# A three-branch mixer in seven-product form: the branch outputs join it, two of them ahead of the gates

## The chip, the cores and the metric

One core of a Trainium2 chip runs the whole program. The metric is device time in microseconds (us); single instructions are given in us or ns. TensorE is PE, VectorE DVE, ScalarE ACT, GpSimd POOL, and SP issues the loads of weights.

## The reference

Two blocks run one after the other, float32 throughout. The change is in the mixer of the first, which has two layers. Layer 0 works on 768 token columns (512 of `x` and 256 of the context), layer 1 on 512.

```python
def mixer_merge(p, attn, w_attn_o, gmlp_norm_g, gmlp_ws, gmlp_bs, w_gmlp_o,
                conv_w, conv_b, conv_norm_g, conv_norm_b, w_conv_o, w_out):
    a_out = attn @ w_attn_o
    gu = jax.nn.gelu(p[..., GU_OFF:GV_OFF])
    gv = rms_norm(jax.nn.gelu(p[..., GV_OFF:CG_OFF]), gmlp_norm_g)
    g_out = chunk_spatial_gate(gu, gv, gmlp_ws, gmlp_bs) @ w_gmlp_o
    c_out = conformer_conv(p[..., CG_OFF:GATE_OFF], conv_w, conv_b, conv_norm_g, conv_norm_b, w_conv_o)
    gates = jax.nn.sigmoid(p[..., GATE_OFF:])
    ga = gates[..., :D_MODEL]
    gg = gates[..., D_MODEL:2 * D_MODEL]
    gc = gates[..., 2 * D_MODEL:]
    return (ga * a_out + gg * g_out + gc * c_out) @ w_out
```

`conformer_conv` takes 2048 columns of `p`, multiplies one half by the sigmoid of the other, runs a depthwise convolution of 31 taps along the tokens, normalises over the 1024 channels (mean, then variance), applies SiLU and multiplies by `w_conv_o`. `p` is the normalised input times `w_in`.

## The kernel before

Everything in the mixer lies channel-major: eight tiles of 128 channels on the partitions, tokens along the columns. Weights come in blocks of 1024 x 512 (2 MB) into a ring of two slots. SP issues the loads in a fixed order, each when the block two before it is used up. Every engine runs its own list in the order of the program, and semaphores tie the lists together; the order is written by hand in five functions called `mixing`.

**Units.** The part of `w_in` that makes the two halves of the convolution's input and the three gates is multiplied in *units*. A unit makes two channel tiles for all tokens by Strassen's seven products in Winograd's arrangement: the 1024 x 256 weights are cut into quarters a11, a12, a21, a22, the right side (1024 channels by 2h tokens, h = 384 in layer 0 and 256 in layer 1) into b11 to b22. Seven products of four matmuls each (`multiply`, L2490; 128 x 128 weights by h columns) take the place of eight. DVE makes three sums of the weights and one difference in place (`weight_sums`, L2939), two units ahead. The three differences of the right side are made once, during attention (L2762 to L2768). ACT moves partial products from PSUM to scratch in `x` (`opened`, `second`, `third`, `fourth`, `closed`), DVE adds them up (`first_sum`, `second_sum`, `third_sum`), ACT takes sigmoids (`finished`). A unit's seventh product (`close`) is issued after the next unit's first. Units alternate between PSUM banks 0 to 2 and 3 to 5.

**Plain tiles.** The three branch outputs (gmlp, attention, convolution; `outs`, L2529) are made by plain products, 8 channel tiles each: `product` (L2361) has 8 k-steps, each with a matmul of 512 columns and in layer 0 one of 256. ACT moves a tile to `branch`, POOL multiplies it by its gate and adds it to `acc` (L2004 to L2007).

The order on PE in both layers is: units 0 to 9 (0, 1, 4, 5 sigmoid half, 2, 3, 6, 7 linear half of the convolution's input, from 8 on gates), four plain tiles, units 10 and 11, four tiles, 12 and 13, four tiles, 14 and 15, four tiles, unit 16, then the mean over channels (`over_channels`, L2552: ones times the sum of the 8 tiles), units 17 and 18, the variance, unit 19, and after SiLU the eight tiles of the convolution's branch. Then `token_major` (L2405) multiplies `acc` by `w_out`.

**The convolution** is DVE's: 248 instructions (31 taps, 8 tiles; L2883 and L2886), 798 columns wide in layer 0 and 512 in layer 1. They are handed out between the sums of the units by `convolve(count)`:

```python
                taps = convolution(l)
                f1, f2, f3, f4 = ((5, 3, 6, 22), (4, 3, 5, 24))[l]
```

f1 taps follow the first sum, f2 the second, f3 the third, and f4 fill the plain tiles. After the last tap come seven adds over the tiles (`conv_total`), and when PE has the mean, `centre` subtracts it, ACT squares (`conv_squares`), DVE adds the squares (`add_square`) between centring steps, PE sums over channels, ACT takes the root (`conv_root`), DVE the reciprocal (L3034) and the scaling (`conv_scale`), ACT the SiLU (`conv_silu`).

Of the kernel before, what the change touches and what calls it, by code (L numbers as in the profile page):

```python
# [16 lines left out]
ALU = mybir.AluOpType  # L17
# [3 lines left out]
P = 128  # L21
# [27 lines left out]
class Chain:  # L49
# [26 lines left out]
def build_program(nc, t, out):  # L76

    ctx = ExitStack()
    with ctx:
# [57 lines left out]
        branch = kt[:, :, :]  # L137
        gates = (acc, u_cm, q_cm)
# [4 lines left out]
        def conv_slot(l, j, start, n):  # L143

            if l == 0 and j == KT + 1:
                return rope_state[:, start:start + n]
            return rc[:, RD + j * SLOT[l] + start:RD + j * SLOT[l] + start + n]

        MIX = 20
        MIX_BLOCK = (0, 1, 2, 3, 4, 6, 8, 10, 12, 13)  # L150
        MIX_SET = (1, 0, 1, 0, 1, 0, 1, 0, 1, 0, 0, 1, 1, 0, 0, 1, 1, 0, 1, 0)
        SIGMOIDS, PRODUCTS = (0, 1, 4, 5), (2, 3, 6, 7)
# [18 lines left out]
        def mix_pair(u):

            buf = acc if u < 12 else gates[(u - 8) // 4]
            return buf[:, 2 * (u % 4):2 * (u % 4) + 2, :]

        def mix_quadrants(l, u):

            h, pair = half_of(l), mix_pair(u)
            return pair[:, 0, 0:h], pair[:, 0, h:2 * h], pair[:, 1, 0:h], pair[:, 1, h:2 * h]

        def mix_sums(u):
            return kvt[:, 1536 * (u % 2):1536 * (u % 2) + 1536].rearrange("p (m k n) -> p m k n", m=3, k=4)

        def mix_turned(l, m):

            if l == 0:
# [3 lines left out]
            return ht[:, 4 * m:4 * m + 4, TOK:NALL]  # L190

# [10 lines left out]
        def mix_loaded(l, u):  # L202

            b = mix_first[l] + MIX_BLOCK[u // 2]
            return b % 2, (wl[b % 2], 16 * (b // 2 + 1))

        def out_bank(b, j):

            return 6 if j % 2 == 0 else 3 * MIX_SET[18 if b == 2 else 8 + 4 * b + 2 * (j // 4)]

# [70 lines left out]
        s_cgb_sb = signal("cgb_sb", *[4] * DEPTH)  # L281
        s_glu_ready = signal("glu_ready", *[4] * DEPTH)
        s_mix_t = signal("mix_t", *[1] * DEPTH)
        s_mix_s = signal("mix_s", *[MIX] * DEPTH)
        s_mix_ps = signal("mix_ps", *[6 * MIX] * DEPTH)
        s_mix_cp = signal("mix_cp", *[4 * MIX] * DEPTH)
        s_mix_sb = signal("mix_sb", *[3 * MIX] * DEPTH)
        s_mix_end = signal("mix_end", *[MIX] * DEPTH)
        s_mix_last = signal("mix_last", *[MIX] * DEPTH)
        s_rope_back = signal("rope_back", 16)  # L290
        s_pads = signal("pads", *[1] * DEPTH)
        BR = [KT] * (3 * DEPTH)
# [478 lines left out]
        s_tm_sb = signal("tm_sb", 9, after=s_cgb_sb)  # L771
# [1040 lines left out]
        def _(sp):  # L1812
# [27 lines left out]
            for l in range(DEPTH):  # L1840
# [1387 lines left out]
```

## Time and profile before

| | us |
|---|---|
| median of 3 runs | 4011.41 (4007.57 to 4018.51) |
| the profiled execution's own time | 4016.94 |
| its span, first to last instruction | 4015.1 |
| PE busy | 3840.9 (96%) |
| DVE busy | 2348.8 (58%) |
| ACT, POOL busy | 940.4, 289.5 |
| mixing stage of layer 0 on the timeline | 544 to 1178.7 |
| mixing stage of layer 1 | 2233 to 2655.5 |

[...] The chain of waits is followed back from the last instruction; where PE is in it without a gap, PE sets the time. Times in a row are microseconds from the start of the span unless marked ns.

### The profile page before, as it was taken

How to read it: one execution, taken by the hardware profiler on the slowest of the kernel's cores; microseconds unless marked ns; L12 is line 12 of the kernel's file. 1: busy time of each engine (PE TensorE's matmuls, PEld its weight loads, DVE VectorE, ACT ScalarE, POOL GpSimd, SP SyncE). 2: the span in 40 equal slices, each digit the busy share in tenths (PEclk: the TensorE clock that was granted, in tenths of full speed). 3: DMA queues.
4: the chain of work that ended last, by engine and by line, in shares of the span. 5: the costliest groups of instructions: out<-in, count | busy, mean ns of one | idle time of the engine just before them, and what ended most of it. 6: DMA issues, size and time to landing. Idle time of an engine off the chain costs nothing.

```text
span 4015.1 us, 34032 instructions
## 1 busy us (share of the span) xinstructions
PE 3840.9 (96%) x13274; PEld 2260.0 (56%) x13274; DVE 2348.8 (58%) x3855; ACT 940.4 (23%) x1913; POOL 289.5 (7%) x257
## 2 busy tenths in 40 slices
PE   7999889999899999999999999999999999899999
PEld 3444455555454554554444876646665458657665
DVE  5893548885404456556315599515666456736666
ACT  2103421111303111113125111312111334431111
POOL 1110000122021000000000012110000000000000
PEclk9999999999999999999999999999999999999999
DMA  7652001111212111111210122222222202002221
GB/s 273 215 200 69 6 22 63 42 63 57 80 61 58 63 63 42 63 63 52 77 63 6 53 74 84 84 79 100 84 84 84 81 33 87 9 33 73 84 94 74
DMA packets 126640, 300.51 MB, mean 75 GB/s; under 512 B 5394, under 2 KB 13634, under 8 KB 126480
## 3 DMA queue, kind: packets, MB, share of 16 engines
q1 hardware_dynamic: 108720, 239.73, 16.7%
q0 software_dynamic: 17760, 58.61, 4.4%
q8 instruction: 105, 1.72, 0.2%
q14 instruction: 55, 0.45, 0.0%
HBM read 296.14 MB, written 2.18 MB: 74 GB/s over the span
## 4 chain that ended last, share of the span: by engine, by line
PE 86%; DVE 9%; ACT 2%; DMA 2%; issue 1%; POOL 0%; DVEq 0%; SPq 0%; ACTq 0%
PE psum L447 32%; PE psum L2493 15%; PE psum L2365 13%; PE psum L2417 12%; PE psum L2359 3%; PE psum L1127 2%; PE psum L2462 2%; PE psum L2445 1%; DVE sb_kvt L2796 1%; DMA sb_rc<-in_ada_w 1%; DVE sb_rc L2796 1%; PE psum L1233 1%; DMA sb_ra<-in_ada_w 1%; ACT sb_rc L2047 1%; ACT sb_rb L2047 1%
## 5 line engine op out<-in xcount | busy, mean ns | idle before, releaser
L447 PE MATMUL psum<-sb_ring,sb_rc 128*128 128x512 f32 x868 | 393.5, 595 | 7.5 <-DVE sb_rc L593 7.5
L2886 DVE SCALAR_TENSOR_TENSOR sb_rc<-sb_rc,sb_vec 128x512 f32<-128x512 f32 (+1 forms) x450 | 384.1, 916 | 0.0
L2047 ACT ACTIVATE sb_rc<-psum 128x512 f32<-128x512 f32 (+3 forms) x295 | 146.9, 518 | 988.8 <-DVE sb_ra L609 309.5
L2417 PE MATMUL psum<-sb_ring,sb_ht 128*128 128x512 f32 x832 | 365.7, 598 | 3.5 <-ACT sb_ht L2047 2.8
L447 PE MATMUL psum<-sb_ht,sb_ring 128*128 128x256 f32 (+1 forms) x1152 | 306.3, 416 | 0.0
L447 PEld LDWEIGHTS psum<-sb_ring,sb_rc 128*128 128x128 f32 x868 | 165.0, 191 | 217.1 <-issue 204.8
L2365 PE MATMUL psum<-sb_rc,sb_ring 128*128 128x512 f32 (+1 forms) x768 | 278.5, 524 | 2.7 <-ACT sb_rc L2047 2.7
L2493 PE MATMUL psum<-sb_ht,sb_ring 128*128 128x384 f32 (+1 forms) x960 | 276.5, 436 | 0.8 <-DVE sb_rc L3118 0.8
L2047 ACT ACTIVATE sb_rc<-sb_rc 128x512 f32<-128x512 f32 (+3 forms) x248 | 153.1, 680 | 526.4 <-DVE sb_rc L578 526.2
L2417 PEld LDWEIGHTS psum<-sb_ring,sb_ht 128*128 128x128 f32 x832 | 157.4, 191 | 206.4 <-issue 200.1
L447 PE MATMUL psum<-sb_rb,sb_rc 128*128 128x512 f32 x588 | 268.3, 592 | 0.0
L447 PEld LDWEIGHTS psum<-sb_ht,sb_ring 128*128 128x128 f32 x1152 | 219.9, 191 | 71.2
L2493 PEld LDWEIGHTS psum<-sb_ht,sb_ring 128*128 128x128 f32 x960 | 183.8, 192 | 79.9 <-issue 4.0
L2365 PEld LDWEIGHTS psum<-sb_rc,sb_ring 128*128 128x128 f32 x768 | 146.6, 191 | 132.3 <-issue 120.7
L2365 PE MATMUL psum<-sb_ht,sb_ring 128*128 128x512 f32 (+1 forms) x528 | 202.4, 542 | 0.0
L447 PE MATMUL psum<-sb_kvt,sb_rc 128*128 128x256 f32 (+1 forms) x672 | 187.9, 424 | 9.4 <-DVE sb_kvt L528 9.4
L447 PEld LDWEIGHTS psum<-sb_rb,sb_rc 128*128 128x128 f32 x588 | 111.9, 190 | 133.7 <-issue 131.1
L2758 DVE TENSOR_REDUCE sb_red<-psum 128x1 f32<-128x768 f32 (+1 forms) x80 | 68.0, 850 | 198.5 <-PE psum L2446 187.6
L2047 ACT ACTIVATE sb_x<-psum 128x384 f32<-128x384 f32 (+1 forms) x160 | 69.8, 436 | 462.3 <-PE psum L2493 442.4
L2047 ACT ACTIVATE sb_kvt<-psum 128x512 f32<-128x512 f32 (+5 forms) x154 | 78.9, 534 | 416.7 <-PE psum L2365 302.3
L2493 PE MATMUL psum<-sb_ht,sb_kvt 128*128 128x256 f32 (+1 forms) x640 | 165.0, 406 | 0.0
L447 PEld LDWEIGHTS psum<-sb_kvt,sb_rc 128*128 128x128 f32 x672 | 130.4, 195 | 59.2 <-issue 20.3
(414 smaller groups left out, 5595.3 us busy)
## 6 DMA issues: line engine op xcount, KB each, us to landing
sb_ring<-in_w_in SPq DMA_DIRECT2D x37, 2048.0 KB, 7.8
sb_ring<-in_w_ff SPq DMA_DIRECT2D x32, 2048.0 KB, 8.0
sb_ring<-in_w_ffn SPq DMA_DIRECT2D x16, 2048.0 KB, 7.8
sb_rc<-in_ada_w POOLq DMA_DIRECT2D x26, 1024.0 KB, 5.8
sb_ra<-in_ada_w POOLq DMA_DIRECT2D x14, 1024.0 KB, 5.8
sb_ring<-in_w_gmlp_o SPq DMA_DIRECT2D x4, 2048.0 KB, 7.6
sb_ring<-in_w_attn_o SPq DMA_DIRECT2D x4, 2048.0 KB, 7.6
sb_ring<-in_w_conv_o SPq DMA_DIRECT2D x4, 2048.0 KB, 7.6
```

The lines of the kernel that those rows point to most:

```text
L447: last = pe.matmul(bank(to, width), left[k], right[k], start=k == 0, stop=k == depth - 1)
L1127: last = pe.matmul(pj_bank(g, w), ht[:, k, g % 4 * P:(g % 4 + 1) * P], ring[:, slots[g // 4], k, 0:w], start=k == 0, stop=k == KT - 1)
L1233: last = pe.matmul(bank(u % 2, P, h * P), bt[:, u % 4, h, :], xi[:, u, h, :], start=True, stop=True)
L2047: return act.activation(out_, in_, f, **kw)
L2359: return pe.transpose(out_, in_, ident[0:k, 0:k])
L2365: last = pe.matmul(bank(b + v, m), ring[:, slot, k, j * P:(j + 1) * P], rhs[:, k, a:a + m], start=k == 0, stop=k == KT - 1)
L2417: last = pe.matmul(bank(4 + g % 4, width), lhs[:, k, at:at + P], ring[:, slot, k, 0:width], start=k == 0, stop=k == KT - 1)
L2462: last = pe.matmul(bank(6 + o % 2, m), kv[:, kt_, v0:v0 + HD], PT[:, k, 0:m], start=k == 0, stop=k == len(tiles) - 1)
L2493: last = pe.matmul(bank(to, h), left[:, k, :], right[:, k, :], start=start and k == 0, stop=k == 3, skip_group_check=True)
L2758: ch.link(dve.tensor_reduce(red[:, 6 + u % 2:7 + u % 2], bank(2 * (u % 2), nk * P), AX.X, ALU.max))
L2796: return stt(total, w, c_, total, op0=ALU.mult, op1=ALU.add)
L2886: step = stt(out_, in_, vec[:, j, k:k + 1], out_, op0=ALU.mult, op1=ALU.add)
```

## The change

1. The branch outputs are made by units too: in layer 0 all three (units 4 to 7 gmlp, 8 to 11 attention, 28 to 31 convolution), in layer 1 the convolution's alone; its other two stay plain (`plain_outs`), 16 tiles in one piece after unit 15. Units are numbered anew: layer 0 runs 32 (0 to 31), layer 1 24 (0 to 3 and 12 to 31). 0, 1, 12, 13 are the sigmoid half, 2, 3, 14, 15 the linear half, 16 to 27 the gates.
2. The right side's four differences of each such branch are made by DVE within the stage (`turn_right`).
3. The first two outputs come before their gates and go straight to `acc` and `u_cm`. POOL multiplies by the gate and adds in place, two channel tiles (1536 or 1024 columns) at a time, once a gate's unit is finished. The third branch is joined by DVE (`join`).
4. The taps of tiles 4 to 7 may start only after units 14 and 15; f1, f2, f3 are 4, 3, 4 and 4, 2, 3, from the fifth unit on, and one tap lies after the first and one after the third instruction of `weight_sums`. Layer 1 puts 140 taps under the plain tiles.
5. The mean comes before unit 24, the variance before unit 26, the SiLU in unit 27. All eight tiles are centred in one piece, and the squares are added in unit 25.
6. The loads follow the new order; `x` is reloaded from the end of the 28th unit on; `rope_state` becomes a part of `rc`.

```diff
-                for b in range(3):
-                    run = 3 * l + b
-                    for j in range(KT):
-                        pool.wait_ge(*s_bo_sb.at(run, j + 1))
-                        o = branch[:, j % 2, 0:n * P]
-                        g = gates[b][:, j, 0:n * P]
-                        if b == 0:
-                            pool.tensor_tensor(g, o, g, ALU.mult).then_inc(s_merged.sem, 1)
-                        else:
-                            ch.link(pool.tensor_tensor(o, o, g, ALU.mult))
-                            pool.tensor_tensor(acc[:, j, 0:n * P], acc[:, j, 0:n * P], o, ALU.add).then_inc(s_merged.sem, 1)
...
+                for u in range(16, 24):
+                    pool.wait_ge(*s_sigmoid.at(l, u - 11))
+                    p = slice(2 * (u % 4), 2 * (u % 4) + 2)
+                    g = q_cm[:, p, 0:n * P]
+                    if u < 20:
+                        pool.wait_ge(*s_bo_sb.at(0, KT)) if l else None
+                        pool.tensor_tensor(acc[:, p, 0:n * P], acc[:, p, 0:n * P], g, ALU.mult).then_inc(s_merged.sem, 1)
+                    else:
+                        o = u_cm[:, p, 0:n * P]
+                        pool.wait_ge(*s_merged.at(l, u - 19))
+                        ch.link(pool.tensor_tensor(o, o, g, ALU.mult))
+                        pool.tensor_tensor(acc[:, p, 0:n * P], acc[:, p, 0:n * P], o, ALU.add).then_inc(s_merged.sem, 1)
...
+                for i, u in enumerate(MIX_UNITS[l]):
+                    if l and u == 16:
+                        plain_outs(i - 1)
+                    if i == first:
+                        pe.wait_ge(*s_conv_ready.at(l, KT + 1))
...
+                        over_channels(lambda v, a, m: conv_slot(l, KT, v * (TOK + 2 * PAD), m), s_mean_ps)
+                    if i == first + 2:
+                        pe.wait_ge(*s_centred.at(l, KT + 1))
+                        over_channels(lambda v, a, m: u_cm[:, 0, a:a + m], s_var_ps)
                     if u % 2 == 0:
                         slot = take()
...
+                    unit(i, slot, i > 0 and not (l and u == 16))
+                close(MIX[l] - 1)
...
-                ch.link(tt(s_[:, 0, :, :], a21, a22, ALU.add))
+                ch.note(tt(s_[:, 0, :, :], a21, a22, ALU.add))
+                done = ch.n
+                convolve(1)
+                ch.reach(done)
                 ch.note(tt(a21, a11, a21, ALU.subtract))
-                ch.link(tt(s_[:, 1, :, :], s_[:, 0, :, :], a11, ALU.subtract))
+                ch.note(tt(s_[:, 1, :, :], s_[:, 0, :, :], a11, ALU.subtract))
+                done = ch.n
+                convolve(1)
+                ch.reach(done)
                 tt(s_[:, 2, :, :], a12, s_[:, 1, :, :], ALU.subtract).then_inc(s_mix_s.sem, 1)
...
+                def convolve(count):
+                    for _ in range(min(count, 2 * CONVK * begun[1] - begun[0])):
+                        next(taps)
+                        begun[0] += 1
...
+                for i, u in enumerate(MIX_UNITS[l]):
+                    mid = 4 <= i < first
+                    fill = convolve if mid else none
+                    if i == first:
+                        convolve(CONVK * KT)
+                        conv_total(l)
+                        conv_mean(l)
+                        centre(l, range(KT))
+                    if i == first + 3:
+                        dve.wait_ge(*s_std_sb.at(l, 1))
+                        ch.link(dve.reciprocal(kt[:, 1, 0:NT[l] * P], kt[:, 1, 0:NT[l] * P]))
+                        conv_scale(l, range(KT))
+                    if u == 28:
+                        dve.wait_ge(*s_conv_cm.at(l, KT))
+                        for m in range(4):
+                            turn_right(l, u, m)
+                    first_sum(l, i)
...
+                    fill(f1)
+                    if i == first + 1:
+                        for j in range(1, 4):
+                            add_square(l, j)
+                    second_sum(l, i)
...
+                    fill(f2)
+                    third_sum(l, i)
...
+                    if i == first + 1:
+                        for j in range(4, KT):
+                            add_square(l, j)
+                    if not (l and u in (14, 15)):
+                        lead(i, fill)
+                    fill(f3)
+                    if l and u == 15:
+                        gated_linear(l, i)
+                        begun[1] += 1
+                        convolve(OUT_TAPS)
...
+                    if u > 28:
+                        join(l, i - 1)
+                join(l, MIX[l] - 1)
```

**DVE's list, layer 0, just ahead of the sum over channels.** `sb_x,psum` and `sb_ra<-sb_x` are the sums of a unit, `sb_ring` and `sb_kvt` the weight sums, `128x798` taps and adds of the convolution. Before:

```order
L2960 TENSOR_TENSOR sb_ra<-sb_x,psum 128x384
L2966 TENSOR_TENSOR sb_ra<-sb_x,psum 128x384
L2971 TENSOR_TENSOR sb_ra<-sb_x 128x384
L2947 TENSOR_TENSOR sb_kvt<-sb_ring 128x512
L2948 TENSOR_TENSOR sb_ring<-sb_ring 128x4x128
L2949 TENSOR_TENSOR sb_kvt<-sb_kvt,sb_ring 128x512
L2950 TENSOR_TENSOR sb_kvt<-sb_ring,sb_kvt 128x512
L2901 TENSOR_TENSOR sb_rc<-sb_rc 128x798
L2903 TENSOR_TENSOR sb_rc<-sb_rc 128x798 x6
```

and with the change:

```order
L2963 TENSOR_TENSOR sb_ra<-sb_x 128x384
L2928 TENSOR_TENSOR sb_kvt<-sb_ring 128x512
L2868 SCALAR_TENSOR_TENSOR sb_rc<-sb_rc,sb_vec 128x798
L2932 TENSOR_TENSOR sb_ring<-sb_ring 128x4x128
L2933 TENSOR_TENSOR sb_kvt<-sb_kvt,sb_ring 128x512
L2868 SCALAR_TENSOR_TENSOR sb_rc<-sb_rc,sb_vec 128x798
L2937 TENSOR_TENSOR sb_kvt<-sb_ring,sb_kvt 128x512
L2868 SCALAR_TENSOR_TENSOR sb_rc<-sb_rc,sb_vec 128x798 x11
L2883 TENSOR_TENSOR sb_rc<-sb_rc 128x798
L2885 TENSOR_TENSOR sb_rc<-sb_rc 128x798 x6
```

Thirteen taps now stand between the unit's third sum and the seven adds (L2883, L2885) that the mean waits for; before there was none.

**DVE's list, layer 0, unit 25, with the change.** L2900 are the adds of squares.

```order
L2950 TENSOR_TENSOR sb_ra<-sb_x,psum 128x384
L2900 TENSOR_TENSOR sb_rc<-sb_rc 128x768 x3
L2957 TENSOR_TENSOR sb_ra<-sb_x,psum 128x384
L2963 TENSOR_TENSOR sb_ra<-sb_x 128x384
L2900 TENSOR_TENSOR sb_rc<-sb_rc 128x768 x4
L2928 TENSOR_TENSOR sb_kvt<-sb_ring 128x512
L2932 TENSOR_TENSOR sb_ring<-sb_ring 128x4x128
```

Four of the seven adds stand after the unit's third sum; before they were spread over two units, all ahead of the last unit's first sum.

## Rows read from the trace of the kernel before

**Rows 1.** The page: busy time, and the chain by engine

```profile
PE 3840.9 (96%) x13274; PEld 2260.0 (56%) x13274; DVE 2348.8 (58%) x3855; ACT 940.4 (23%) x1913; POOL 289.5 (7%) x257
...
PE 86%; DVE 9%; ACT 2%; DMA 2%; issue 1%; POOL 0%; DVEq 0%; SPq 0%; ACTq 0%
```

**Rows 2.** What TensorE waited for, 544 to 1180 us: total us, times, longest

```profile
PE psum L2554 <- DVE sb_rc L2903: 10.9, 1, 10.9
...
PE psum L2417 <- POOL sb_rb L2007: 4.8, 1, 4.8
...
PE psum L2365 <- ACT sb_rc L2047: 1.9, 1, 1.9
```

**Rows 3.** The same view, 2233 to 2656 us

```profile
PE psum L2554 <- DVE sb_rc L2903: 8.6, 1, 8.6
```

**Rows 4.** The chain in order of time: start us, us, what

```profile
544.03 178.27 PE psum L2493 x552
...
722.30 10.32 PE psum L2365 x32
...
1089.34 84.53 PE psum L2365 x256
...
2349.26 6.87 PE psum L2365 x16
...
2378.46 22.45 PE psum L2493 x104
```

**Rows 5.** DVE timeline, one unit: start us, us, engine, line, operation

```profile
643.02 0.55 DVE L2960 TENSOR_TENSOR sb_rb<-sb_x,psum 128x384 f32<-128x384 f32 x1
...
643.49 4.88 DVE L2886 SCALAR_TENSOR_TENSOR sb_rc<-sb_rc,sb_vec 128x798 f32<-128x798 f32 x5
...
648.29 0.54 DVE L2966 TENSOR_TENSOR sb_rb<-sb_x,psum 128x384 f32<-128x384 f32 x1
...
660.52 0.55 DVE L2960 TENSOR_TENSOR sb_rb<-sb_x,psum 128x384 f32<-128x384 f32 x1
```

**Rows 6.** DVE's timeline, a 1536-wide subtraction during attention

```profile
460.21 1.75 DVE L2782 TENSOR_TENSOR sb_x<-sb_ht,sb_x 128x1536 f32<-128x1536 f32 x1
```

**Rows 7.** DVE's timeline, the linked adds of the sum over channels

```profile
1018.61 6.12 DVE L2903 TENSOR_TENSOR sb_rc<-sb_rc 128x798 f32<-128x798 f32 x6
```

**Rows 8.** DVE's timeline, beside merges on POOL, layer 0

```profile
900.03 2.19 DVE L2948 TENSOR_TENSOR sb_ring<-sb_ring 128x512 f32<-128x512 f32 x1
...
906.57 2.59 DVE L2886 SCALAR_TENSOR_TENSOR sb_rc<-sb_rc,sb_vec 128x798 f32<-128x798 f32 x1
```

**Rows 9.** POOL's timeline, merges of layer 0

```profile
892.50 9.17 POOL L2006 TENSOR_TENSOR sb_kvt<-sb_kvt,sb_rc 128x768 f32<-128x768 f32 x1 [46.16 <-ACT sb_kvt L2047]
...
911.62 2.08 POOL L2006 TENSOR_TENSOR sb_kvt<-sb_kvt,sb_rc 128x768 f32<-128x768 f32 x1 [3.31 <-ACT sb_kvt L2047]
...
1001.22 1.80 POOL L2007 TENSOR_TENSOR sb_rb<-sb_rb,sb_kvt 128x768 f32<-128x768 f32 x1
```

**Rows 10.** DVE by line and shape, 616 to 955 us: busy us, mean ns

```profile
L2886 DVE SCALAR_TENSOR_TENSOR sb_rc<-sb_rc,sb_vec 128x798 f32<-128x798 f32 x209 | 210.3, 1064 | 0.0
...
L2948 DVE TENSOR_TENSOR sb_ring<-sb_ring 128x512 f32<-128x512 f32 x11 | 15.1, 1370 | 0.4
...
L2949 DVE TENSOR_TENSOR sb_kvt<-sb_kvt,sb_ring 128x512 f32<-128x512 f32 x11 | 12.3, 1122 | 0.0
```

**Rows 11.** DVE's timeline, one add of squares in layer 1

```profile
2563.86 0.69 DVE L2918 TENSOR_TENSOR sb_rc<-sb_rc 128x512 f32<-128x512 f32 x1 [6.79 <-ACT sb_rc L2047]
```

**Rows 12.** DVE's timeline, after the square root in layer 0

```profile
1067.55 4.95 DVE L3034 RECIPROCAL sb_kvt<-sb_kvt 128x768 f32<-128x768 f32 x1 [1.81 <-ACT sb_kvt L2047]
...
1072.54 3.84 DVE L2936 TENSOR_TENSOR sb_rc<-sb_rc,sb_kvt 128x512 f32<-128x512 f32 x8
```

**Rows 13.** ScalarE's timeline, SiLUs of layer 0

```profile
1076.57 2.51 ACT L2047 ACTIVATE sb_rc<-sb_rc,sb_vec 128x512 f32<-128x512 f32 x4
```

**Rows 14.** Stretch: us, busy us of engines with instructions, clock, DMA share, GB/s

```profile
1089.40:1092.00 2.60, 2.60 (x6) 1.49 (x7) 0.00 (x0) 2.59 (x4) 0.00 (x0) 0.72 1.03 399
```

More of the change, by code:

```diff
@@ L65, in meet, with reach @@
         self.engine.wait_ge(self.sem, self.n - back + self.turn)
+    def reach(self, n):
+        self.engine.wait_ge(self.sem, n + self.turn)
     def enter(self, i, steps):
@@ L2194, in finished @@
-                    last.then_inc(s_cgb_sb.sem, 1)
-                else:
-                    h, pair = half_of(l), mix_pair(u)
-                    fn(pair[:, 0, 0:2 * h], pair[:, 0, 0:2 * h], ACT.Sigmoid)
-                    fn(pair[:, 1, h:2 * h], pair[:, 1, h:2 * h], ACT.Sigmoid)
-            def outs(l, b, tiles):
-                run = 3 * l + b
-                for j in tiles:
-                    act.wait_ge(*s_bo_ps.at(run, j + 1))
-                    if j >= 2:
-                        act.wait_ge(*s_merged.at(run, j - 1))
-                    elif b:
-                        act.wait_ge(*s_merged.at(run - 1, KT - 1 + j))
-                    for v, (a, m) in enumerate(streams(l)):
-                        last = fn(branch[:, j % 2, a:a + m], bank(out_bank(b, j) + v, m))
-                    last.then_inc(s_bo_sb.sem, 1)
@@ L2484, in mixing @@
                 h = half_of(l)
-                b11, b12 = ht[:, 0:4, 0:h], ht[:, 0:4, h:2 * h]
-                b21, b22 = ht[:, 4:8, 0:h], ht[:, 4:8, h:2 * h]
-                t1, t2, t4 = (mix_turned(l, m) for m in range(3))
                 slot_of = {}
@@ L2547, in outs, with plain_outs @@
+                def plain_outs(pending):
+                    for g in range(2 * KT):
+                        if g % 4 == 0:
+                            slot = take()
+                        if g >= 2:
+                            pe.wait_ge(*s_bo_sb.at(0, g - 1))
+                        if g == KT:
                             pe.wait_ge(*s_att_sb.at(l, OH[l]))
-                        product(out_bank(b, j), slot, j % 4, rhs, streams(l)).then_inc(s_bo_ps.sem, 1)
-                        if j == 4 * c and pending is not None:
+                        product(6 + g % 2, slot, g % 4, (u_cm, q_cm)[g // KT], streams(l)).then_inc(s_bo_ps.sem, 1)
+                        if g == 0:
```

560 lines of the change are left out of this document (270 added, 290 removed).

## The prediction

> **What bounds the kernel now.** I read the page first, then the chain of waits in order of time, then who waited for whom on TensorE, then the timelines of the two mixing stages. The page says that PE is busy 3840.9 of 4015.1 us and carries 86% of the chain [rows 1]; the clock is nearly always granted. So a microsecond is won either by giving PE fewer columns or by closing one of its gaps, and the gaps of the mixing stages are few. In layer 0 (544 to 1180 us) PE waits 10.9 us for the sum over channels (DVE L2903), 4.8 us for the last merge on POOL and 1.9 us for the convolution's branch [rows 2]; in layer 1 the first of them is 8.6 us [rows 3], and the others are smaller than in layer 0. DVE is not on the path outside them. But the reader should see how full it is: one unit's round of DVE (three sums, four weight sums, 14 taps) runs from 643.02 to 660.52 = 17.5 us [rows 5], beside 56 matmuls of 0.323 us = 18.1 us of PE [rows 4]. That is the second limit, and the change leans on it.
>
> **What is saved: columns.** (Matmul records come two to an instruction.) A plain tile of layer 0 is 32 records in 10.32 us, and a unit is 56 records at 178.27 / 552 = 0.323 us, 18.1 us for two tiles [rows 4]. 24 plain tiles (247.7 us) become 12 units (217.0 us): -30.7 us. In layer 1 only the third branch is changed: 8 tiles of 6.87 us become 4 units of 56 x 22.45 / 104 = 12.1 us [rows 4]: 55.0 to 48.4, -6.6 us. Together -37.3 us, all on the path. The right side's differences are cheap: a 128x1536 subtraction took 1.75 us [rows 6]; the first four lie in unit 1, where DVE has no taps yet, the second four in units 7 and 8, where DVE has 1.5 us per unit over and some 7 us of lateness before PE feels it, and the third four start once the branch is ready and end before PE's second product of unit 28 plus two more: 0. The weight sums between taps save a few tenths per unit on an engine that is not waited for there: 0. The DMA bytes are the same, each block is still asked for two units ahead, and x's reload comes earlier: 0.
>
> **What is added: the wait for the sum over channels, layer 0.** Before, DVE has no tap left ahead of it, and the wait of 10.9 us is the third sum (1.1 us with its wait for ACT), four weight sums (17.5 less 14 taps and three sums of 0.47, that is 2.7) and seven linked adds (7 x 1.02, six of them in 6.12 us [rows 7]). Now the taps are spread so thin (13 a unit, only 124 of them allowed before units 14 and 15 give the second half) that after unit 23 there are 2 + 11 left, as the order of DVE's rows shows: 13 x 0.96 us (five taps lie between 643.49 and 648.29 [rows 5]) = +12.5, with 0.3 for the later third sum **+12.8 us**.
>
> **The same wait, and POOL.** DVE's round is now 13 taps, 17.5 - 0.96 = 16.6 us, so DVE has 1.5 us over per unit. POOL's merges move from beside plain tiles into units 17 to 23, at double width: one operation each for units 16 to 19, two each for 20 to 22, ten ahead of the sum over channels. What such an operation does to DVE shows at 900 to 907 us: a weight sum, elsewhere 0.69 us, takes 2.19, and a tap 2.59 instead of 1.04 while POOL works [rows 8], 1.5 us for a POOL operation that alone takes 1.80 us [rows 9]. Over 616 to 955 us the excess of the means (1370 and 1122 ns over 690 for eleven each of L2948 and L2949, 1064 over 1040 for 209 taps [rows 10]) comes to 17.3 us in these groups alone for 16 POOL operations, some of them beside an idle DVE. 1536 wide they take 3.6 us, so about 3.3 us from DVE each: 33 us, less the 1.5 us over in seven units (10.6): **+22 us**. It shows partly as PE gaps in units 21 and 22 (DVE over 8 us late, so that ACT's first eviction of the next unit is late), the rest ahead of the statistics. Bounds: 0, if POOL is held off instead, and 33 if no idle time takes any. I take 22, by the rows with POOL at work [rows 8, 10], nearest in kind. In layer 1 an operation is 1024 wide, PE's unit 12.1 and DVE's round 11.0 us, and the taps end in unit 13: DVE is late in one unit only, +2.5 us (bounds 0 and 8); the 140 taps under the plain tiles, at most the 0.69 us of an add of that width [rows 11], make 97 us beside 16 x 6.87 = 110 of PE. Its wait of 8.6 us [rows 3] stays.
>
> The Trainium skill ("SBUF — State Buffer", section "SBUF: two separate sides") says that DVE with two SBUF inputs and GpSimd take one shared port pair in turn, whoever starts first holding it for the whole instruction. By that rule POOL would wait one tap at most, and the sum keeps its +22. The row of 892.50, where POOL took 9.17 us beside an unbroken run of taps [rows 9], does not agree, and is rival A.
>
> **The variance.** The squares were added between centring steps; now four of seven come after unit 25's third sum, and PE waits for the last before unit 26. They are linked adds of 768 columns, nearly those of [rows 7] in width: 1.1 us for the third sum and 4 x 1.0 = **+5.1 us**; layer 1, with 0.9 and 0.72 each (0.69 and a link [rows 11]), **+3.9**. At least the adds themselves, 4.0 and 2.8; no more than all seven, 8.2 and 6.
>
> **The branch itself.** After the square root come the reciprocal (4.95 us), 16 scalings (7.7 us) [rows 12] and eight SiLUs (2.51 us for two tiles [rows 13]). The square root now comes after unit 26, where it was beside the matmuls ahead of unit 19. The last SiLU ends about 21.7 us after unit 27 begins, PE's products after 18.1: a wait of 3.6 in place of 1.9 [rows 2], **+1.8 us**; layer 1 by the same steps **+1.5**. After the gap the matmuls run slow for a while: the granted clock is 0.72 from 1089.4 to 1092.0 [rows 14], partly the 1.2 GHz level, after a pause of 1.9 us; what that cost is 84.53 us for 256 records worth 82.6 [rows 4]. One such gap is new in layer 0, **+1.9**, and perhaps half of one in layer 1, **+0.7**.
>
> **The end.** The last merge was POOL's 4.8 us [rows 2]; now DVE has four 1536-wide operations of 1.7 us after the last third sum, of which 5.0 us lie past PE: 0.
>
> **Sum.** -37.3 + 12.8 + 22 + 2.5 + 5.1 + 3.9 + 1.8 + 1.5 + 1.9 + 0.7 = **+14.9 us**. The profiled execution took 4016.9 us by its own clock (span 4015.1), 5.5 above the runs' median of 4011.4; against the median the forecast is 4026.3. About 0.3% (12 us) is what a measurement here can tell from no change, so "slower" begins at 4023.4.
>
> **Rivals.**
> A. *POOL gives way.* POOL's merges are starved as at 892.50 and DVE loses nothing. For it is the row of 892.50. Against it: between other instructions there are now runs of four taps or fewer, but for the last 11, and at 911.62 POOL got in among taps in 2.08 us [rows 9]. Without 22 and 2.5 us the sum is -9.6: 4001.8 us, not slower. The point from which it decides: when POOL takes less than 21.6 of these 24.5 us, the change is within 12 us of no change. 27%.
> B. *DVE becomes the bound throughout.* No idle time hides any of POOL's work, layer 1 loses its 8, and every gap of over 4 us brings back slow matmuls: 11 and 5.5 us more, and some 2 for the clock: about 4045 us. For: DVE is 92% full in its rounds. Against: sums from PSUM wait for PE in most rounds. 17%.
> C. *The adds and taps hide anyway*, because DVE makes up the taps in the plain stretch it had idle: without 12.8, 22 and 2.5 us the sum is -22.4, 3989 us. Against it is the order of the instructions: PE waits for them by name. 10%.
> The forecast has 46%, from 4016 to 4036.
>
> **Numbers.** The range from 4000 to 4041 takes in A and the forecast and leaves out C and the upper part of B. Slower: two thirds of the forecast and B and little else, 0.49; within 0.3%: most of A and a third of the forecast, 0.38; faster 0.13.
>
> **What would show it.** TensorE's waits: for L2885 (the sum over channels) once, 35 to 46 us in all with the gaps of units 21 and 22 in layer 0, 8.6 in layer 1; for the adds of squares 5.1 and 3.9; for ACT ahead of unit 28, 3.6. The page should have PE's busy time down by 37. DVE's taps and weight sums beside POOL's 1536-wide operations with means well above 1.04 and 0.69 us. If the wait for L2885 is near 24 us with no gap in units 21 and 22, A holds. If it is near 10, I have the taps wrong.

## The result, and the profile after

The changed kernel takes 4023.89 us (median of 10 runs, 4016.51 to 4033.11) against 4010.71 before (10 runs beside them, 4007.43 to 4018.51): ratio 1.0032, 95% interval 1.0022 to 1.0042. That is slower by 13 us, 0.32% and so only just past the 0.3% at which the prediction lets "slower" begin; the forecast was 15 slower, 4026.3. The profiled execution took 4029.18 us, its span 4027.4, 12.3 above that of before.

The page, as in [rows 1]: busy time, and the chain by engine.

```profile
PE 3810.8 (95%) x13274; PEld 2261.7 (56%) x13274; DVE 2459.9 (61%) x3999; ACT 950.3 (24%) x1937; POOL 189.8 (5%) x203
...
PE 83%; DVE 11%; ACT 2%; DMA 1%; issue 1%; DVEq 0%; SPq 0%; ACTq 0%
```

PE works 30 us less (the forecast said 37; the rest went into slower matmuls, see the clock below), and the chain runs less through PE and more through DVE. What TensorE waited for, 544 to 1200 us, as in [rows 2]:

```profile
PE psum L2544 <- DVE sb_rc L2885: 34.8, 1, 34.8
PE psum L2479 <- ACT sb_x L2054: 7.1, 3, 4.4
PE psum L2544 <- DVE sb_rc L2900: 5.1, 1, 5.1
PE psum L2406 <- DVE sb_rb L3000: 4.7, 1, 4.7
PE psum L2479 <- ACT sb_rc L2054: 3.2, 1, 3.2
```

And in layer 1, as in [rows 3], the same view from 2240 to 2680 us:

```profile
PE psum L2544 <- DVE sb_rc L2885: 8.6, 1, 8.6
PE psum L2544 <- DVE sb_rc L2900: 3.8, 1, 3.8
PE psum L2406 <- DVE sb_rb L3000: 3.3, 1, 3.3
PE psum L2479 <- ACT sb_rc L2054: 2.0, 1, 2.0
PE psum L2479 <- ACT sb_x L2054: 1.8, 2, 1.3
```

Every wait that the forecast named is there: the sum over channels with gaps at the units before it (41.9 us, forecast 35 to 46), the adds of squares (5.1 and 3.8, forecast 5.1 and 3.9), the SiLU (3.2, forecast 3.6), the last merge unchanged (4.7). The 7.1 us are two gaps ahead of the seventh product of unit 21 and of unit 22 and one of 0.6. PE's timeline shows them; the brackets hold the idle time before a row:

```profile
944.10 2.85 PE L2479 MATMUL psum<-sb_x,sb_ring 128*128 128x384 f32 x8 [2.07 <-ACT sb_x L2054]
...
966.80 4.23 PE L2479 MATMUL psum<-sb_x,sb_ring 128*128 128x384 f32 x8 [4.37 <-ACT sb_x L2054]
...
1018.71 2.93 PE L2544 MATMUL psum<-sb_rc,sb_ones 128*128 128x512 f32 x4 [34.77 <-DVE sb_rc L2885]
```

The column saving is there too. A stage is read here from the first record of its units to the first of `token_major`. In layer 0 it was 1178.66 - 543.87 = 634.8 us, of which 18.3 us were waits: 616.5 of matmuls. With the change it is 1190.79 - 544.50 = 646.3 us, 54.9 of them waits: 591.4. That is 25 less and not 30.7; the rest are matmuls at the lower clock, as the experiments show (x1_thin_pool, without the gaps at units 21 and 22 and without a slow start at unit 28, has 586.1). Layer 1: 426.6 and 428.9 us. Between the stages nothing moved (1050.2 and 1050.1 us from the one to the next), and what follows the second is 2.1 us shorter, which is no effect of the change: in its edits that part takes 1353.2 to 1359.9 us, with 1357.6 in the change and 1359.7 before.

What bounds the wait stands in DVE's timeline. Two of POOL's rows, and DVE's at the same time:

```profile
976.45 3.49 POOL L2013 TENSOR_TENSOR sb_rc<-sb_rc,sb_ra 128x1536 f32<-128x1536 f32 x1 [15.08 <-ACT sb_ra L2054]
980.02 4.05 POOL L2014 TENSOR_TENSOR sb_rb<-sb_rb,sb_rc 128x1536 f32<-128x1536 f32 x1
```

```profile
976.57 4.22 DVE L2868 SCALAR_TENSOR_TENSOR sb_rc<-sb_rc,sb_vec 128x798 f32<-128x798 f32 x1
980.71 3.91 DVE L2937 TENSOR_TENSOR sb_kvt<-sb_ring,sb_kvt 128x512 f32<-128x512 f32 x1
```

A tap of 1.04 us takes 4.22, a weight sum of 0.69 takes 3.91: DVE stands still for 3.2 us each time, nearly as long as POOL's operation takes where DVE is not in its way (3.43 us at 1032.48). And DVE is idle for only 0.4 us in these 177: by line, from 841.5 us to the mean at 1018.7 (busy us, mean ns, then idle before), the sums that take PE's products never wait for them:

```profile
L2868 DVE SCALAR_TENSOR_TENSOR sb_rc<-sb_rc,sb_vec 128x798 f32<-128x798 f32 x109 | 129.9, 1244 | 0.0
L2937 DVE TENSOR_TENSOR sb_kvt<-sb_ring,sb_kvt 128x512 f32<-128x512 f32 x8 | 15.2, 1896 | 0.0
...
L2950 DVE TENSOR_TENSOR sb_ra<-sb_x,psum 128x384 f32<-128x384 f32 x8 | 4.4, 548 | 0.4 <-issue 0.4
L2957 DVE TENSOR_TENSOR sb_ra<-sb_x,psum 128x384 f32<-128x384 f32 x8 | 4.4, 546 | 0.0
```

Just before that it stood idle, though. When the 124 taps of the first half are used up, units 14 and 15 have not yet given the second:

```profile
805.40 0.56 DVE L2950 TENSOR_TENSOR sb_ra<-sb_x,psum 128x384 f32<-128x384 f32 x1 [6.34 <-PE psum L2479]
810.56 0.55 DVE L2957 TENSOR_TENSOR sb_ra<-sb_x,psum 128x384 f32<-128x384 f32 x1 [4.60 <-PE psum L2479]
813.65 0.56 DVE L2963 TENSOR_TENSOR sb_ra<-sb_x 128x384 f32<-128x384 f32 x1 [2.54 <-ACT sb_x L2054]
...
823.46 0.55 DVE L2950 TENSOR_TENSOR sb_ra<-sb_x,psum 128x384 f32<-128x384 f32 x1 [6.59 <-PE psum L2479]
```

These four gaps are 20.1 us, nearly all unused, a few units ahead of an engine that is full. The forecast had not seen that. The first tap of the second half starts at 825.93 us, and from there to the mean it is 192.8 us.

### The profile page after: what moved, and what is told of

It reads as the page before. It is cut to its first block, busy times and chain, and to the rows that moved or that the text cites. A ratio compares the mean times of both kernels' runs of the same rounds, so it can differ in the third digit from the quotient of the medians.

```text
span 4027.4 us, 34271 instructions
## 1 busy us (share of the span) xinstructions
PE 3810.8 (95%) x13274; PEld 2261.7 (56%) x13274; DVE 2459.9 (61%) x3999; ACT 950.3 (24%) x1937; POOL 189.8 (5%) x203
## 4 chain that ended last, share of the span: by engine, by line
PE 83%; DVE 11%; ACT 2%; DMA 1%; issue 1%; DVEq 0%; SPq 0%; ACTq 0%
PE psum L457 32%; PE psum L2479 20%; PE psum L2406 12%; PE psum L2354 6%; PE psum L2348 3%; PE psum L1137 2%; PE psum L2451 2%; DVE sb_rc L2868 1%; PE psum L2434 1%; DVE sb_kvt L2778 1%; ACT sb_rc L2054 1%; PE psum L1243 1%; DVE sb_rc L2778 1%; DMA sb_ra<-in_ada_w 1%; ACT sb_rb L2054 1%
## 5 line engine op out<-in xcount | busy, mean ns | idle before, releaser
L2868 DVE SCALAR_TENSOR_TENSOR sb_rc<-sb_rc,sb_vec 128x798 f32<-128x798 f32 (+1 forms) x480 | 437.6, 972 | 0.0
L2054 ACT ACTIVATE sb_x<-psum 128x384 f32<-128x384 f32 (+1 forms) x224 | 99.5, 444 | 715.7 <-PE psum L2479 613.8
L2054 ACT ACTIVATE sb_rc<-sb_rc 128x512 f32<-128x512 f32 (+3 forms) x233 | 144.0, 684 | 526.3 <-DVE sb_rc L588 526.2
L457 PEld LDWEIGHTS psum<-sb_ht,sb_ring 128*128 128x128 f32 x1152 | 219.8, 191 | 71.2
L2479 PEld LDWEIGHTS psum<-sb_ht,sb_ring 128*128 128x128 f32 x960 | 185.4, 194 | 80.7 <-issue 4.0
L2354 PEld LDWEIGHTS psum<-sb_ht,sb_ring 128*128 128x128 f32 x528 | 99.3, 190 | 99.6 <-issue 94.0
L2054 ACT ACTIVATE sb_rb<-psum 128x768 f32<-128x768 f32 (+5 forms) x155 | 100.6, 649 | 224.1 <-PE psum L2406 84.2
L2406 PE MATMUL psum<-sb_ring,sb_rb 128*128 128x512 f32 x320 | 141.7, 604 | 8.0 <-DVE sb_rb L3000 8.0
```

The costliest lines, as they stand in the source:

```text
L457: last = pe.matmul(bank(to, width), left[k], right[k], start=k == 0, stop=k == depth - 1)
L2054: return act.activation(out_, in_, f, **kw)
L2354: last = pe.matmul(bank(b + v, m), ring[:, slot, k, j * P:(j + 1) * P], rhs[:, k, a:a + m], start=k == 0, stop=k == KT - 1)
L2406: last = pe.matmul(bank(4 + g % 4, width), lhs[:, k, at:at + P], ring[:, slot, k, 0:width], start=k == 0, stop=k == KT - 1)
L2479: last = pe.matmul(bank(to, h), left[:, k, :], right[:, k, :], start=start and k == 0, stop=k == 3, skip_group_check=True)
L2868: step = stt(out_, in_, vec[:, j, k:k + 1], out_, op0=ALU.mult, op1=ALU.add)
```

## The experiments

All of them are edits of the changed kernel. The ratio is to the kernel before, measured beside them; the stages are those of the profiled execution, measured as above; the waits are PE's, in layer 0, for the mean and, behind the plus sign, for ACT's evictions and DVE's weight sums in the units. Five of the layer 0 stages hold a slow start at unit 28 that the others lack (last section): it is worth 2.8 us in the change, x4_linked, x8_squares and x10_petotal, and 1.7 in x9_all. The waits do not depend on it.

| run | ratio, 95% interval | stage, layer 0 / 1, us | waits, us |
|---|---|---|---|
| before | 1 | 634.8 / 426.6 | 10.9 + 0.6 |
| the change | 1.0032, 1.0022 to 1.0042 | 646.3 / 428.9 | 34.8 + 7.1 |
| x1_thin_pool | 0.9966, 0.9956 to 0.9976 | 623.3 / 426.6 | 23.6 + 0.6 |
| x3_more_taps | 1.0040, 1.0028 to 1.0052 | 650.6 / 427.5 | 13.9 + 25.5 |
| x6_thin_more | 0.9977, 0.9966 to 0.9987 | 622.2 / 426.6 | 10.9 + 9.8 |
| x4_linked | one run, 4029.09 us | 649.1 / 429.8 | 36.6 + 6.1 |
| x2_dve_merge | 0.9993, 0.9981 to 1.0004 | 629.7 / 427.8 | 30.4 + 0.6 |
| x5_order | 1.0012, 1.0001 to 1.0022 | 635.5 / 427.5 | 23.8 + 8.3 |
| x8_squares | 1.0022, 1.0011 to 1.0032 | 642.9 / 425.1 | 34.7 + 7.1 |
| x10_petotal | 1.0001, 0.9992 to 1.0011 | 639.0 / 423.0 | 20.3 + 5.4 |
| x7_order_dve | 0.9954, 0.9939 to 0.9969 | 619.8 / 426.6 | 10.9 + 8.1 |
| x9_all | 0.9906, 0.9888 to 0.9923 | 609.8 / 417.1 | 0 + 8.1 |

**Is it POOL?** The merges are cut to a column:

```diff
-pool.tensor_tensor(acc[:, p, 0:n * P], acc[:, p, 0:n * P], g, ALU.mult).then_inc(s_merged.sem, 1)
+pool.tensor_tensor(acc[:, p, 0:1], acc[:, p, 0:1], g[:, :, 0:1], ALU.mult).then_inc(s_merged.sem, 1)
...
-ch.link(pool.tensor_tensor(o, o, g, ALU.mult))
+ch.link(pool.tensor_tensor(o[:, :, 0:1], o[:, :, 0:1], g[:, :, 0:1], ALU.mult))
```

> The changed kernel, with POOL's ten merges ahead of the sum over channels (and the two after it) cut to one column a tile in both layers; waits and signals stay, and the gated sums are left out of the result. The forecast's theory: POOL takes 3.3 us of DVE's time per operation, 22 us of the wait in layer 0 and 2.5 in layer 1, so the time falls by about 24 (21 to 27) to 4000; the gaps ahead of units 21 and 22 vanish and the wait for L2885 in layer 0 falls from 34.8 to about 24 (10.9 as before plus 13 taps). Rival A' (DVE would have idled just as long without POOL's work, for its sums wait for PE anyway): the time falls by under 8 us and the wait for L2885 stays above 32.

The median is 4000.39 us (9 runs), 23.5 below the change's. The gaps at units 21 and 22 are gone and the wait is 23.6 us. DVE by line from 841.5 us to the mean:

```profile
L2868 DVE SCALAR_TENSOR_TENSOR sb_rc<-sb_rc,sb_vec 128x798 f32<-128x798 f32 x109 | 108.1, 1045 | 0.0
...
L2937 DVE TENSOR_TENSOR sb_kvt<-sb_ring,sb_kvt 128x512 f32<-128x512 f32 x8 | 5.5, 684 | 0.0
L2950 DVE TENSOR_TENSOR sb_ra<-sb_x,psum 128x384 f32<-128x384 f32 x8 | 4.4, 554 | 5.8 <-issue 4.1 <-PE psum L2479 1.6
L2957 DVE TENSOR_TENSOR sb_ra<-sb_x,psum 128x384 f32<-128x384 f32 x8 | 4.4, 554 | 5.3 <-PE psum L2479 5.3
```

The same 109 taps take 108.1 in place of 129.9 us and the same eight weight sums 5.5 in place of 15.2: 31.5 us for ten operations of POOL, 3.15 each. 11.1 us of it come back as idle time of DVE, which is the 10.6 that the forecast set off. So the forecast's theory holds, and A' is out. The mean comes at 454.6 us of the stage in place of 474.2, 19.6 earlier.

**Does it matter who merges?** The eight merges move to DVE's list, each behind the third sum of the next unit:

```diff
+                    if 17 <= u < 25:
+                        merge(l, u - 1)
                     if not (l and u in (14, 15)):
                         lead(i, fill)
```

> The changed kernel with the eight merges taken from POOL and given to DVE, same width, each after the third sum of the next unit. Theory (POOL's operation costs DVE 3.1 to 3.2 us of its time while it runs, an operation of DVE's own of this size 1.75 us): ten operations ahead of the sum over channels in layer 0 cost 17.5 in place of 31.4 us, so L2885's wait and the gaps together fall by 12 to 14 us, layer 1 by 2: time 4009 (4006 to 4012). Rival (the work itself is what costs, whoever does it, and DVE's own list grows by it): no gain, 4024 or above.

4008.08 us, 15.8 less than the change, and the whole computation is done. An operation is 1.75 us here (four of them by line, with the taps at their full speed):

```profile
L2857 DVE SCALAR_TENSOR_TENSOR sb_rc<-sb_rc,sb_vec 128x798 f32<-128x798 f32 x109 | 108.2, 1046 | 0.0
L2998 DVE TENSOR_TENSOR sb_rb<-sb_rb,sb_ra 128x1536 f32<-128x1536 f32 x4 | 7.0, 1751 | 0.0
```

So the full engine does the work of the idle one in 1.75 us, and to leave it to POOL costs it 3.15. The rival is out. The time is as expected. The mean comes 12.5 us earlier in its stage (461.7 in place of 474.2), within the 12 to 14, though the waits fall by only 10.9, since the matmuls between them ran faster. In layer 1 the gain is 1.1 us and not 2: its wait for the mean grows from 8.6 to 11.0.

**Are the leftover taps a cost of their own?** 16 taps a unit in place of 13, once with POOL's merges as they are and once with thin ones:

```diff
-                f1, f2, f3 = ((4, 3, 4), (4, 2, 3))[l]
+                f1, f2, f3 = ((5, 4, 5), (4, 2, 3))[l]
```

> The changed kernel with 16 taps per unit in layer 0 in place of 13 (f1, f2, f3 = 5, 4, 5 and two in the weight sums), so that no tap is left ahead of the mean. The forecast's step (taps are spread too thin, 13 left over cost 12.8 us): 12 us faster, 4012. The rival, which the trace of the changed kernel suggests (DVE has no idle time from 841.5 to 1018.7 us, so it is the sum of its work that counts, not where its taps stand): the mean comes no earlier; the wait for L2885 falls by some 12 us, and the gaps between units 16 and 23 grow by as much; time within 3 us of 4024 or up to 5 above it, since the clock falls at more gaps.

> Both edits together: POOL's merges cut to one column, and 16 taps per unit in layer 0. Now DVE is not full, so the forecast's step should hold: against the kernel with thin merges alone the leftover taps go, 12.5 us less wait for L2885, with 0.8 us of DVE lateness per unit (18.9 of work against 18.1 of PE) for 8 units, 6 us, given back: 6 to 12 us faster than the kernel with thin merges, about 3992. Rival (leftover taps never counted by themselves): no difference between the two.

x3_more_taps: the wait for the mean falls by 21 us to 13.9, and PE waits 24.2 us in twelve gaps for ACT, behind DVE's late sums:

```profile
PE psum L2479 <- ACT sb_x L2054: 24.2, 12, 5.4
PE psum L2544 <- DVE sb_rc L2885: 13.9, 1, 13.9
```

The stage is 4.3 us longer, the ratio 1.0040. The mean comes even 8.7 us later in it. Units 8 to 12 now wait too, where more taps only use up the first half earlier, and that pushes units 14 and 15, and the first tap of the second half with them. In x3_more_taps it is

```profile
832.94 1.30 DVE L2865 TENSOR_SCALAR sb_rc<-sb_rc,sb_vec 128x798 f32<-128x798 f32 x2
```

and in the changed kernel

```profile
825.93 1.30 DVE L2865 TENSOR_SCALAR sb_rc<-sb_rc,sb_vec 128x798 f32<-128x798 f32 x2
```

which in the stage is 289.8 in place of 281.4 us. From that tap to the mean it is 193.1 us, in the changed kernel 192.8. Where DVE is full, a tap costs the same wherever it stands. The gaps cost clock on top: the matmuls take 598.3 us in place of 591.4.

In x6_thin_more the wait does fall to the 10.9 us of before, but 9.8 us are waited in the units, 6.6 of it in units 8 to 12. The stage is 1.1 us shorter, and the two medians differ by 2.8 us the other way; the intervals overlap. The expectation of 6 to 12 us failed. The trace shows two effects that cancel. The second half starts 8.4 us later than in x1_thin_pool (289.8 and 281.4 us of the stage), and from its first tap to the mean it is 164.1 us in place of 173.2, 9.1 less. So without POOL's work the step holds from that tap on, and what it gives is lost by the taps that the edit adds ahead of it. More taps from there on alone, in this order of units, were not tried.

**The weight sums between taps.**

```diff
-                        weight_sums(l, i + 2, fill)
+                        weight_sums(l, i + 2, none)
...
-                f1, f2, f3 = ((4, 3, 4), (4, 2, 3))[l]
+                f1, f2, f3 = ((4, 3, 6), (4, 2, 5))[l]
```

> The changed kernel with the four weight sums linked one behind the other again, and the two taps that stood between them given after them (13 taps per unit as before in layer 0, 9 in layer 1). The forecast counted this part of the change at 0. If DVE's time counts one for one while it is full (units 16 to 23), the links' 0.3 to 0.4 us per unit come to 3 us more wait for L2885 (37 to 38 us in place of 34.8, or the gaps ahead of units 21 and 22 grow). If the forecast's 0 is right: the waits stay within 1 us.

The stage of layer 0 is 2.8 us longer, that of layer 1 0.9. The mean comes 2.6 us later in its stage, and from the first tap of the second half to the mean it is 195.2 us in place of 192.8. That agrees with the 3 us on DVE. The waits grow by only 0.8 us, since matmuls between the gaps ran slower; by the waits alone the forecast's 0 could not be ruled out. It was run once, and its whole time, 4029.09 us, is that of the changed kernel's profiled execution (4029.18): that the alternation gains time is not shown, only that it shortens DVE's list.

**DVE's idle time around unit 14.**

```diff
-        MIX_UNITS = (tuple(range(32)), (*range(4), *range(12, 32)))
+        MIX_UNITS = ((*range(13), 14, 13, *range(15, 32)), (*range(4), *range(12, 32)))
...
-                    if not (l and u in (14, 15)):
+                    if l == 0 and i in (12, 15):
+                        lead(i - 1, fill)
+                    if not (l == 0 and i in (11, 14) or l and u in (14, 15)):
                         lead(i, fill)
```

> The changed kernel with units 13 and 14 exchanged in layer 0 (order 12, 14, 13, 15): the linear half of tiles 4 and 5 comes a unit (18.1 us) earlier, and with it the second half of the taps, at which DVE stood idle 20 us between 805 and 841 us. Theory (from there on it is the sum of DVE's work that sets the mean): 13 to 18 us less of waits in layer 0, the lower end if 13 taps a unit leave DVE 1.5 us idle per unit again; time 4008 (4005 to 4012). Rival (POOL's share comes back as a wait elsewhere, or the blocks, freed a unit later now, are waited for): under 5 us, with TensorE or DVE waiting for a weight block around units 13 to 16.

The stage is 10.8 us shorter, the waits 9.8; the median (10 runs) is 4018.35, 5.5 lower, and by the ratios the gain is some 8 us. It is under the 13 to 18 expected, and the time is above the 4005 to 4012. (2.8 of the stage's 10.8 us are the slow start at unit 28, which this execution lacks.) The idle time had not gone: two gaps of 4.7 us are left, and a round without its weight sums has a new one of 5.15 us a little earlier, where the changed kernel idles 0.82.

```profile
769.75 0.55 DVE L2951 TENSOR_TENSOR sb_ra<-sb_x,psum 128x384 f32<-128x384 f32 x1 [5.15 <-PE psum L2479]
...
806.80 0.55 DVE L2951 TENSOR_TENSOR sb_ra<-sb_x,psum 128x384 f32<-128x384 f32 x1 [4.70 <-PE psum L2479]
...
824.86 0.56 DVE L2951 TENSOR_TENSOR sb_ra<-sb_x,psum 128x384 f32<-128x384 f32 x1 [4.71 <-PE psum L2479]
830.02 0.55 DVE L2958 TENSOR_TENSOR sb_ra<-sb_x,psum 128x384 f32<-128x384 f32 x1 [0.76 <-PE psum L2479]
```

From 200 us into the stage to the mean DVE idles 17.6 us in place of 25.2, 7.6 less, and the mean comes 7.4 us earlier (466.8 in place of 474.2): one for one. The theory holds, its size was wrong. (The waits fall by more, 9.8, since the matmuls between them ran slower.) PE waits 1.3 us for weight sums and nowhere for a block.

**The adds of squares.** ACT squares tiles 0 to 3 already in unit 24, and DVE's adds of tiles 4 to 7 go between unit 25's second and third sum:

```diff
                     second_sum(l, i)
+                    if i == first + 1:
+                        for j in range(4, KT):
+                            add_square(l, j)
...
-                    if i == first + 1:
-                        for j in range(4, KT):
-                            add_square(l, j)
                     if not (l
```

> The changed kernel with the squares made a unit earlier on ACT (tiles 0 to 3 in unit 24) and all seven adds of squares ahead of unit 25's third sum. The forecast's step (four adds behind the third sum are the wait ahead of unit 26, 5.1 and 3.9 us; 1.1 of each is the third sum's own and stays): -4.0 in layer 0 and -2.8 in layer 1, 7 us in all, 4017. Rival (ACT, loaded with squares, evicts unit 25's products late and PE waits in the unit instead): the wait for L2900 falls and one for ACT of 2 to 4 us appears; time 4020 to 4024.

The waits fall from 5.1 to 2.0 and from 3.8 to 1.7, 5.2 in all where 6.8 were expected, and no wait for ACT takes their place. The medians differ by 0.7 us (by the ratios 4, with overlapping intervals), so a gain in time is not shown. The mechanism holds by the waits; I had overlooked that four adds of 0.98 us are more than the 3.1 us between the two sums, so that the third sum is late itself.

**The mean on PE.**

```diff
+                def total_of_tiles():
+                    for j in range(KT):
+                        if j % 2 == 0 or j == KT - 1:
+                            pe.wait_ge(*s_conv_ready.at(l, min(2 * (j // 2 + 1), KT - 1) if j < KT - 1 else KT))
+                        for v, (a, m) in enumerate(streams(l)):
+                            last = pe.matmul(bank(6 + v, m), ones[:, :], conv_slot(l, j, v * (TOK + 2 * PAD), m), start=j == 0, stop=j == KT - 1)
+                    last.then_inc(s_mean_ps.sem, 1)
...
-                        conv_total(l)
```

> The changed kernel with PE adding the eight tiles for the mean itself (eight pairs of ones-products accumulated in PSUM, six tiles of them in the gap where PE stands idle), DVE's seven adds gone. Theory (the adds are 7.2 us of the wait in layer 0, and the last two tiles' products take 2.9 us each at the low clock): 5 us less in layer 0; in layer 1, where the wait is 8.6 us and no tap is left, eight products of 0.87 us without a gap, 4 us less: 4015. Rival (the products for eight tiles cost as many columns as the adds cost wait): within 3 us of 4024.

4014.29 us, 9.6 less, as expected. The stages are 7.3 and 5.9 us shorter. Six tiles' products run in the gap that is there anyway, and the last two take 4.27 us:

```profile
986.69 7.90 PE L2552 MATMUL psum<-sb_rc,sb_ones 128*128 128x512 f32 x24
1014.89 4.27 PE L2552 MATMUL psum<-sb_rc,sb_ones 128*128 128x512 f32 x8 [20.30 <-DVE sb_rc L2875]
```

**Together.** x7_order_dve: DVE merges (units 22 and 23 in unit 24), units 13 and 14 exchanged, 15 taps a unit from the fifteenth on. x9_all: with it the mean on PE and the squares a unit earlier, all seven adds ahead of unit 25's second sum.

> Two causes removed together: the merges on DVE (those of units 22 and 23 in unit 24) and units 13 and 14 exchanged, with 15 taps a unit in layer 0 from the fifteenth unit on. Theory (the wait for the mean in layer 0 is the sum of DVE's work less its idle time): the merges give 16 us as measured, DVE's 20 us of idle time around unit 14 come down to 5, and the two operations of unit 22 leave the list ahead of the mean (3.5 us, 2.5 in layer 1); the wait for the sum over channels reaches its floor, the 10.9 us of the kernel before, with nothing at units 21 and 22: about 3987 (3982 to 3994), 0.6% faster than before. Rival (the two causes overlap, each takes the same idle time): no better than 4000.

> The same, and PE adds up the tiles for the mean, and the squares are made a unit earlier with all seven adds ahead of unit 25's second sum. From the runs of the parts: the mean 5 us in layer 0 and 4 in layer 1 as measured alone; the adds of squares 5 and 3.8 us, all of their wait, since they no longer stand between the second and the third sum: about 3969 (3963 to 3978), 1% faster than before. Rival (in layer 0 the floor is now the third sum and the weight sums, so that the mean's part gives half): 3975 and above.

x7_order_dve: a median of 3996.55 us, with the kernel before at 4015.59 beside it: 0.9954, which on the 4010.7 us of before is 3992. So scaled it is 5 us above the expectation and within its range; unscaled it is above it. The wait is at its floor, 10.9 us, but 15 taps a unit and the shifted weight sums leave gaps in the units. Its waits in layer 0:

```profile
PE psum L2533 <- DVE sb_rc L2875: 10.9, 1, 10.9
PE psum L2468 <- ACT sb_x L2043: 5.7, 5, 1.6
...
PE psum L2468 <- DVE sb_kvt L2927: 2.4, 2, 1.7
```

x9_all: 3976.90 us, 0.9906, 3973 on the same footing, expected 3963 to 3978. No wait for the mean or the squares is left in layer 0:

```profile
PE psum L2469 <- ACT sb_x L2043: 5.7, 5, 1.6
PE psum L2396 <- DVE sb_rb L2988: 4.7, 1, 4.7
PE psum L2469 <- ACT sb_rc L2043: 3.2, 1, 3.2
PE psum L2469 <- DVE sb_kvt L2925: 2.4, 2, 1.7
```

It beats both kernels. That the gain is near the columns' 37 us is a coincidence: of the 34.5 us that its two stages are shorter than before's, 8.5 are waits that the kernel before has and this one has not (the mean among them), and 26 are matmul time, at a higher granted clock as well (0.997 and 1.000 in the two stages, 0.989 and 0.988 before).

## Why the prediction was right

The sum by its terms, in us:

| term | forecast | measured |
|---|---|---|
| columns, both layers | -37.3 | layer 0 -30.4: 616.5 of matmuls before, 586.1 in x1_thin_pool; layer 1 -4.5 there, with what the clock took |
| 13 leftover taps | +12.8 | 23.6 - 10.9 = 12.7 (x1_thin_pool) |
| POOL in DVE's time, layer 0 | +22 | waits 41.9 against 24.2 without it: 17.7; the mean 19.6 later |
| the same, layer 1 | +2.5 | 2.3 (stage, x1_thin_pool) |
| adds of squares | +5.1, +3.9 | 5.1, 3.8 |
| later SiLU | +1.8, +1.5 | +1.3 (3.2 for 1.9), +1.2 (2.0 for 0.8) |
| lower clock after gaps | +1.9, +0.7 | 5.3 in layer 0 (591.4 - 586.1), 2.8 of it a slow start at unit 28; 2.8 in layer 1, if the columns gave their 6.6 there, 0.7 of it counted under POOL too |
| the end | 0 | 4.7 for 4.8, in layer 1 3.3 for 3.5 |
| sum | +14.9 | +13.2 (medians), +12.3 (spans) |

The measured rows come from different kernels and do not add up exactly; the two stages together are 13.8 us longer. That the sum came so near is in part luck: POOL's two terms came out 4.5 us below the forecast and the slow matmuls some 5 us above it, and the two offset each other. The sums of the forecast are right but for one slip: by its own figures the adds of squares in layer 1 are 0.9 + 4 x 0.72 = 3.8, not 3.9.

**Columns.** Right: less its waits (37.2 us, the clock's part being small there), x1_thin_pool's stage holds 586.1 us of matmuls, 30.4 under before. In layer 1 it is 407.9 for 412.4, 4.5 less; how much of the missing 2.1 is clock was not measured by itself.

**POOL.** The mechanism, the place and the price were right, from rows of operations half as wide: 3.3 us each forecast, 3.15 measured. (The forecast does not say how it gets from 1.5 us to 3.3; doubled it is 3.0.) Of the 22 us, 17.7 are waits; the mean comes 19.6 earlier without POOL's work, the difference being slower matmuls. The rule of the Trainium skill ("SBUF — State Buffer", section "SBUF: two separate sides") would have POOL wait one tap at most, and here the trace agrees: the operations at 858.65 to 912.82 us took 3.43 to 4.41 us, at most a tap above the 3.43 that one takes alone. The starved row of before (9.17 us [rows 9]) had no match. Every run of taps beside these operations is four or fewer; that this is the reason is an argument and was not tested. Rival A rested on that row and is out. So is C; B asked for no idle time set off, and 11.1 us were.

**Leftover taps.** The number was right, and the reason only half. "The taps are spread so thin" is a cause only where DVE has idle time in its rounds: from the second half's first tap to the mean, 16 taps a unit gained 9.1 us with thin merges (x6_thin_more) and nothing with POOL's work (x3_more_taps). What makes the taps late in the changed kernel is that DVE idles 20 us before units 14 and 15 have given the second half, and is full from then on. x5_order shows it, and x7_order_dve, with the merges on DVE and 15 taps a unit from there, brings the wait to its floor.

**Weight sums between taps.** They were put at 0 because DVE "is not waited for there". That reason was wrong: from the second half's first tap on its work sets the mean, and in the one execution of x4_linked the mean comes 2.6 us later. In the sum it stands in POOL's term: the forecast took DVE's round from the linked form (16.6 us), had its idle time a little low by that, and POOL's part a little high.

**Clock.** This term was too small: 5.3 us in layer 0 where 1.9 were forecast. The two gaps at units 21 and 22 cost slow matmuls too (48 records in 17.13 us from 966.80, worth 15.5), and in this execution the pause ahead of unit 28 cost 2.8 us. PE's busy time fell by 30.1 us and not by 37 for the same reason.

## What to carry to other kernels

When an engine has no idle time left in a stretch, add up its work there; moving work within the stretch gives nothing, and only less work, or a stretch that starts earlier, in what was idle time, does. The time from the stretch's first instruction to what is waited for tells whether it is such a stretch: here 192.8 us with 13 taps a unit and 193.1 with 16. Work given to POOL is not free for a full DVE: here a product or sum of 1536 columns cost DVE 3.15 us when POOL made it and 1.75 us when DVE did. A saving in columns is worth what it is only if the engine that fed the old, slower order can feed the new one; look for the idle time that it had under the part that goes (from 200 us into the stage to the mean DVE idled 72 us before, 25 with the change).

## What the runs showed of the hardware

- POOL and DVE take turns by whole instructions: while POOL ran 3.49 us, DVE's tap took 4.22 in place of 1.04. The tap before is finished first, and POOL got in after at most one.
- The same pause does not always cost the clock. Ahead of unit 28 PE waits 3.23 or 3.24 us in every profiled execution of the change and its edits. In x1_thin_pool the next eight records took 2.82 us, in the changed kernel 5.46, at a granted clock of 0.50 (the 1.2 GHz level):

```profile
1087.48 2.82 PE L2479 MATMUL psum<-sb_rc,sb_ring 128*128 128x384 f32 x8 [3.24 <-ACT sb_rc L2054]
```

```profile
1107.28 5.46 PE L2479 MATMUL psum<-sb_rc,sb_ring 128*128 128x384 f32 x8 [3.24 <-ACT sb_rc L2054]
```

Over units 28 to 31 that is 75.3 against 72.5 us. Of the eleven profiled executions with this pause five had a slow start (eight records in 5.46 us, in x9_all 4.51) and six had none. The Trainium skill ("TensorE: Matmul & The Clock Gate", section "Part 1: The HAM clock gate") says that the number of slow matmuls at a kernel's start varies from run to run of one kernel. No run here shows that, since each of the eleven is of another kernel; they show the like for one pause in the middle. A difference of 3 us between two single profiles is therefore nothing by itself.
